# Memory attention of a hybrid decoder step: scores from x and a folded weight, one step ahead

## The chip, the cores and the metric

One Trainium2 chip, all 8 cores. Each core runs the same program on one of the 8 prompt sequences (2048 tokens) and on 16 of the 128 sample sequences (8 tokens each, 128 tokens together). The metric is the device time in microseconds of the slowest core; lower is better.

## What is computed

One layer of a decoder trunk. `h = RMSNorm(x)` feeds three branches, which are merged by gates and projected once more. The change touches branch M alone, the cross-attention into 256 memory tokens with 4 heads of width 256:

```
z = h @ w_in                                   # q of branch M: columns 8192 to 9215
k, v = split(rms_norm(mem, mem_norm_g) @ w_mem_kv)
s  = einsum('blhd,bmhd->bhlm', q, k) * 256 ** -0.5
p  = softmax(s)
om = einsum('bhlm,bmhd->blhd', p, v) * silu(mg)
y_mem = om @ w_mem_o
```

The prompt's k and v are computed in the kernel from its memory tokens; the sample sequences read theirs from a cache. k of the prompt is also an output of the kernel.

## The kernel before, in words

The whole of h stays on the chip, transposed, as `hT` (128 rows by 8 slices of the 1024 channels by 2176 tokens, bf16). Weights come as blocks of 128x4096 (1024 channels by 512 columns) into four slots `w`, loaded by GpSimd's DMA queue in a fixed order (`w_load`, L1494): block i+4 is asked for when the last matmul on block i is done. Tokens are taken in groups of 512 (four of the prompt) and one of 128 (the sample).

The stages follow one another on TensorE: convolution branch, its output projection with the gate (`pe_project(pe, 1)`, "projection 1", 40 groups of 16 matmuls), in which after every tenth group `pe_memkv` (L464) computes a quarter of k (`KT`) and v (`Vp`) of the prompt; then the memory stage `pe_mem` (L546); projection 2 of its result; the retention branch; the last projections and the output.

The memory stage has 16 steps i = 4h+g, one for head h and prompt group g. Every engine has its order of instructions written out by hand, with waits on semaphores between engines. Before the change, one step consists of

- scores (L565): for four blocks of 128 tokens, two matmuls of 256 columns, with q (`mq`, bf16, scaled by 1/16) as the stationary operand and `KT` moving, into banks 2 and 3;
- q of the next step (`pe_mq`, L503): 2 x 8 matmuls of 512 columns out of `hT`, evacuated by ScalarE (`act_mq`, L947);
- the gate of the next step, in halves e = 0 and 1 (`pe_mg`, L511): 8 matmuls of 512 columns each, then a tanh on ScalarE (L960) and a multiplication on VectorE (`dve_mg`, L1273);
- the softmax: two maxima on VectorE (L1293), four exponentials with sums on ScalarE (L990), a reciprocal (L1296) and four scalings (L1299) on VectorE;
- eight transposes of p on TensorE (L589), their copy by VectorE (L1306), four matmuls with v (L607), and the product with the gate on VectorE (L1330).

The steps of the sample lie between them: `pe_msq` (L537), once a head, makes q and the gate of the 128 sample tokens; `pe_quad` (L517) works off one load of the cache (two in steps g = 0 and 1, four in g = 3), with a softmax of its own (L1318, transposes L613) and a last product (L1324, transposes L621, in `pe_sfin`). A cache load (`ring_fill`, L1519) goes into one of four buffers once the quad that used it is done.

All projections of the stage (q, gate, sample q, sample gate) share banks 0 and 1 in turn: `pe_mproj` (L484) makes projection n wait until projection n-2 has been read out:

```
        mproj = []
        for i in range(16):
            mproj += [('q', (i, 0)), ('q', (i, 1)), ('g', (i, 0)), ('g', (i, 1))]
            if i % 4 == 0:
                mproj += [('sq', (i // 4,)), ('sg', (i // 4,))]
```

Most matmuls of the projections stand in one helper, `mm8` (L345), so the profile puts them all down to L346 and tells them apart by operands and shapes.

Of the kernel before, what the change touches and what calls it, by code (L numbers as in the profile page):

```python
# [139 lines left out]
def _program(numbers, final):  # L140
# [13 lines left out]
    wb = din("wb", [NBLK, 128, 4096])  # L154
# [13 lines left out]
    with contextlib.ExitStack() as es:  # L168
# [56 lines left out]
        mq_mm = tally("mq_mm"); mq_out = tally("mq_out"); mg_mm = tally("mg_mm"); mg_th = tally("mg_th"); mg_out = tally("mg_out")  # L225
# [54 lines left out]
        mq = [H(i * 512, 1024) for i in range(2)]  # L280
# [183 lines left out]
        def pe_memkv(pe, j):  # L464
# [5 lines left out]
            for x in range(2):  # L470
                n = j * 2 + x
                if n >= 2:
                    pe.wait_ge(*kv_stg.at(n - 2))
                o = bank[6 + x]
# [7 lines left out]


        def pe_mproj(pe, n):  # L484

            if n == 0:
                pe.wait_ge(*y_out.at(1, 39))
            elif n == 1:
                pe.wait_ge(*y_out.at(1, 38))
            else:  # L490
                kind, key = mproj[n - 2]
                pe.wait_ge(*{'q': mq_out, 'g': mg_out, 'sq': sq_out, 'sg': sgs_out}[kind].at(*key))
            return bank[n % 2]


        mproj = []
        for i in range(16):
            mproj += [('q', (i, 0)), ('q', (i, 1)), ('g', (i, 0)), ('g', (i, 1))]
            if i % 4 == 0:
                mproj += [('sq', (i // 4,)), ('sg', (i // 4,))]  # L500
        mnum = {key: n for n, key in enumerate(mproj)}

        def pe_mq(pe, i):  # L503
            h, g = i // 4, i % 4
            wait_w(pe, W_MEM + h)
            w = W(W_MEM + h)
            for d in range(2):
                o = pe_mproj(pe, mnum['q', (i, d)])
                mm8(pe, o[:], lambda k: w[:, k, d * 128:(d + 1) * 128], lambda k: hT[:, k, sl(g)]).then_inc(*mq_mm.up(i, d))

        def pe_mg(pe, i, e):  # L511
            h, g = i // 4, i % 4
            w = W(W_MEM + h)
            o = pe_mproj(pe, mnum['g', (i, e)])
            mm8(pe, o[:], lambda k: w[:, k, 256 + e * 128:256 + (e + 1) * 128], lambda k: hT[:, k, sl(g)]).then_inc(*mg_mm.up(i, e))
# [21 lines left out]
        def pe_msq(pe, h):  # L537
            w = W(W_MEM + h)
# [3 lines left out]
            ins.then_inc(*sq_mm.up(h))  # L542
            o = pe_mproj(pe, mnum['sg', (h,)])
            mm8(pe, o[:, 0:256], lambda k: hT[:, k, LP:NT], lambda k: w[:, k, 256:512]).then_inc(*sg_mm.up(h))

        def pe_mem(pe):  # L546
            pe_mq(pe, 0)
            pe_mg(pe, 0, 0)
            pe_mg(pe, 0, 1)
            pe_msq(pe, 0)  # L550
            for i in range(16):
                h, g = i // 4, i % 4
                if g == 0 and h > 0:
                    pe_sfin(pe, h - 1)

                pe.wait_ge(*mq_out.at(i, 1))
                if i == 0:
                    pe.wait_ge(*y_out.at(1, 39))
                    pe.wait_ge(*kv_sb.at(7))
                for x in range(2):  # L560
                    if i > 0:
                        pe.wait_ge(*at_exp.at(i - 1, 2 * x + 1))
                    for c in (2 * x, 2 * x + 1):
                        for d in range(2):
                            ins = pe.matmul(bank[2 + x][:, (c % 2) * 256:(c % 2) * 256 + 256], lhsT=mq[i % 2][:, d * 512 + c * 128:d * 512 + c * 128 + 128],  # L565
                                            rhs=KT[:, h * 2 + d, :], start=d == 0, stop=d == 1)
                    ins.then_inc(*at_mm.up(i, x))
                last = i == 15
# [3 lines left out]
                if not last:  # L572
                    pe_mq(pe, i + 1)
                    pe_mg(pe, i + 1, 0)
                if last:
                    pe_pgroup(pe, 2, 0)
                    pe_pgroup(pe, 2, 1)
                    pe_quad(pe, h, 6)
# [4 lines left out]
                if i > 0:  # L583
                    pe.wait_ge(*pt_out.at(i - 1))
                else:
                    pe.wait_ge(*kv_stg.at(6))
# [5 lines left out]
                if not last:  # L592
                    pe_mg(pe, i + 1, 1)
                    if g == 3:
                        pe_msq(pe, h + 1)
                    if g != 2:
                        pe_quad(pe, h, 2 * g)
                        pe_quad(pe, h, 2 * g + 1)
                else:
                    pe_quad(pe, h, 7)  # L600

                pe.wait_ge(*pt_out.at(i))
                for e in range(2):
                    if i > 0:
                        pe.wait_ge(*av_out.at(i - 1, e))
                    for m in range(2):
# [316 lines left out]
        def act_project(act, b, q0=0):  # L923
            if b == 1:
                act.wait_ge(*ob_cv.at(38))
            for q in range(q0, 40):
                if b == 1 and q == 2:
                    act.wait_ge(*ob_cv.at(39))
                act_pgroup(act, b, q)
                if b == 1 and q % 10 == 9:  # L930
# [16 lines left out]
        def act_mq(act, i):  # L947
            for d in range(2):
                act.wait_ge(*mq_mm.at(i, d))
                if i >= 2:  # L950
                    act.wait_ge(*at_mm.at(i - 2, 1))
                act.activation(out=mq[i % 2][:, d * 512:d * 512 + 512], in_=bank[mnum['q', (i, d)] % 2][:], func=AF.Copy, scale=1.0 / 16).then_inc(*mq_out.up(i, d))  # L952
# [9 lines left out]
        def act_msq(act, h):  # L962
# [6 lines left out]
            ins.then_inc(*sq_out.up(h))  # L969
            act.wait_ge(*sg_mm.at(h))  # L970
# [3 lines left out]

        def act_mem(act):
            act.wait_ge(*merged_first())
            act_mq(act, 0)
            act_mg(act, 0, 0)
            act_mg(act, 0, 1)
            act_msq(act, 0)  # L980
            for i in range(16):
# [3 lines left out]
                for c in range(4):  # L985
                    act.wait_ge(*at_max.at(i, c // 2))
                    if i >= 2:
                        act.wait_ge(*pt_tr.at(i - 2))
                        act.wait_ge(*at_p.at(i - 2, 3))
                    act.activation(out=mp[i % 2][:, c * 256:(c + 1) * 256], in_=bank[2 + c // 2][:, (c % 2) * 256:(c % 2) * 256 + 256], func=AF.Exp,  # L990
                                   bias=nmx[i % 2][:, c:c + 1], scale=1.0, accum_out=rdx[i % 2][:, c:c + 1]).then_inc(*at_exp.up(i, c))
                if i < 15:
                    act_mq(act, i + 1)
                    act_mg(act, i + 1, 0)
                    if g == 2:
                        act.wait_ge(*s_max.at(h))
                        act.activation(out=Ps, in_=bank[7][:, 0:256], func=AF.Exp, bias=nm_s, scale=1.0, accum_out=rd_s).then_inc(*s_exp.up(h))
                    act_mg(act, i + 1, 1)
                    if g == 3:
                        act_msq(act, h + 1)  # L1000
                else:
                    act.wait_ge(*o_nc.end())
# [3 lines left out]

        def merged_first():
            return y_out.at(1, 39)
# [272 lines left out]

        def dve_mem(dve):
            dve_mg(dve, 0, 0)
            dve_mg(dve, 0, 1)
# [606 lines left out]
```

## Time and profile before

| | us |
|---|---|
| median of 3 runs | 1243.52 (1243.4 to 1243.55) |
| the profiled execution's own time | 1244.66 |
| its span, slowest core (core 7) | 1243.1 |
| spans of the 8 cores | 1235.6 to 1243.1 |
| TensorE busy, of the span | 1180.8 (95%) |
| weight loads on TensorE | 612.0 (49%) |
| VectorE busy | 566.8 (46%) |
| ScalarE busy | 470.5 (38%) |
| GpSimd busy | 352.8 (28%) |

Busy time is the sum of the durations, overlaps counted once. A matmul's duration runs from its start to the modelled end of its result, so matmuls in a row overlap and their pace is read from start to start. The memory stage lies between 421 and 612 us of the span. In the rows below PE is TensorE's matmul, PEld its weight load, DVE VectorE, ACT ScalarE, POOL GpSimd.

### The profile page before, as it was taken

To read this page: it belongs to the slowest core of one execution; us is meant where nothing else is said; L and a number is where in the kernel's file an instruction comes from. 1 tells how busy PE (TensorE), PEld (TensorE's weight loads), DVE (VectorE), ACT (ScalarE), POOL (GpSimd) and SP (SyncE) were. 2 spreads that over 40 slices of the span, in tenths; PEclk is the share of its full clock that TensorE was granted. 3 is DMA by queue.
4 is the path that set the end of the run, shared out by engine and by line. 5 is a ranking of instruction groups with operands and counts; after the bars stand their busy time and mean duration, and the time that the engine had idled before them with its cause. 6 is when DMAs were issued, how large, how long until landed. Compare 5 with 4: busy or idle time off the path is not lost.

```text
span 1243.1 us, 22368 instructions; the slowest of 8 cores (1235.6 to 1243.1 us)
## 1 busy us (share of the span) xinstructions
PE 1180.8 (95%) x7438; PEld 612.0 (49%) x7438; DVE 566.8 (46%) x972; ACT 470.5 (38%) x1012; POOL 352.8 (28%) x456
## 2 busy tenths in 40 slices
PE   5789999999999999999899999999999999999997
PEld 2335444445554445445444445555555655544453
DVE  2674444442222254555321236666666575323335
ACT  2543322332222344443322225556565565422222
POOL 2452222221100011011133334434444353332231
PEclk9899999999999999999999999999999999999998
DMA  7535111111555456756411132527546547641225
GB/s 171 176 61 144 35 35 35 34 35 35 107 102 102 95 90 122 136 92 121 88 35 35 35 102 90 169 96 179 168 129 196 171 122 181 152 132 68 102 103 203
DMA packets 45757, 133.07 MB, mean 107 GB/s; under 512 B 5579, under 2 KB 8075, under 8 KB 40782
## 3 DMA queue, kind: packets, MB, share of 16 engines
q0 software_dynamic: 10080, 56.63, 25.4%
q1 hardware_dynamic: 35566, 75.02, 18.1%
q8 instruction: 62, 1.02, 0.3%
q14 instruction: 49, 0.40, 0.1%
HBM read 159.28 MB, written 28.98 MB: 151 GB/s over the span
## 4 chain that ended last, share of the span: by engine, by line
PE 85%; issue 4%; DVE 3%; ACT 3%; DMA 2%; POOL 2%; SPq 0%; DVEq 0%; ACTq 0%; POOLq 0%
PE bank L346 74%; PE bank L676 1%; DMA mgd<-xp 1%; PE bank L727 1%; PE bank L565 1%; DMA w<-wb 1%; PE bank L607 1%; PE bank L691 1%; PE bank L533 1%; ACT work L990 1%; POOL work L1660 1%; PE bank L589 1%; PE bank L656 1%; PE bank L701 1%; DVE mgd L1237 1%
## 5 line engine op out<-in xcount | busy, mean ns | idle before, releaser
L346 PE MATMUL bank<-hT,w 128*128 128x512 bf16 (+1 forms) x3520 | 689.7, 348 | 10.7 <-ACT work L952 4.5
L346 PEld LDWEIGHTS bank<-hT,w 128*128 128x128 bf16 x3520 | 314.3, 98 | 331.8 <-issue 23.9
L346 PE MATMUL bank<-ob,w 128*128 128x512 bf16 (+1 forms) x960 | 196.1, 347 | 2.6 <-DVE work L1458 1.6
L346 PEld LDWEIGHTS bank<-ob,w 128*128 128x128 bf16 x960 | 86.6, 98 | 92.9 <-issue 3.8
L346 PE MATMUL bank<-w,hT 128*128 128x512 bf16 (+1 forms) x576 | 128.9, 367 | 3.0 <-DVE work L1276 3.0
L945 ACT ACTIVATE work<-bank,hbg 128x512 f32<-128x512 f32 (+1 forms) x80 | 49.9, 623 | 184.4 <-PE bank L346 184.4
L1578 POOL TENSOR_TENSOR ob<-work 128x512 bf16<-128x512 f32 (+1 forms) x40 | 45.0, 1126 | 136.6 <-DVE work L1226 127.3
L346 PEld LDWEIGHTS bank<-w,hT 128*128 128x128 bf16 x576 | 55.1, 98 | 51.3 <-issue 3.6
L1634 POOL TENSOR_TENSOR work<-work 128x512 bf16<-128x512 f32 x32 | 40.6, 1269 | 121.3 <-DVE work L1370 121.3
L1500 POOL DMA_DIRECT2D w<-wb x36 | 21.1, 587 | 169.0 <-PE bank L346 159.7
L1267 DVE SCALAR_TENSOR_TENSOR mgd<-work,bank 128x512 bf16<-128x512 f32 (+1 forms) x40 | 23.7, 607 | 94.0 <-ACT work L945 94.0
L1622 POOL TENSOR_TENSOR mgd<-gaux,mgd 128x512 bf16<-128x512 f32 (+1 forms) x40 | 39.9, 1007 | 86.9 <-DVE gaux L1271 86.9
L1271 DVE SCALAR_TENSOR_TENSOR gaux<-work,bank 128x512 f32<-128x512 f32 (+1 forms) x40 | 23.5, 606 | 89.9 <-ACT work L945 89.9
L1458 DVE SCALAR_TENSOR_TENSOR work<-work,bank 128x512 f32<-128x512 f32 (+1 forms) x40 | 24.3, 608 | 87.8 <-ACT work L1126 86.0
L1418 DVE SCALAR_TENSOR_TENSOR work<-work,bank 128x512 f32<-128x512 f32 x64 | 43.7, 683 | 43.0 <-PE bank L727 43.0
L1706 POOL TENSOR_TENSOR mgd<-work,mgd 128x512 bf16<-128x512 f32 (+1 forms) x40 | 40.3, 1009 | 77.7 <-DVE work L1458 77.6
L893 ACT ACTIVATE work<-work,svec 128x512 f32<-128x512 f32 (+1 forms) x40 | 30.0, 749 | 85.6 <-DVE work L1201 85.6
L346 PE MATMUL bank<-work,mgd 128*128 128x512 bf16 x272 | 60.5, 379 | 0.0
L1357 DVE SCALAR_TENSOR_TENSOR work<-work,bank 128x512 f32<-128x512 f32 x60 | 41.1, 686 | 39.1 <-PE bank L676 21.2
L1201 DVE TENSOR_TENSOR work<-bank,work 128x512 f32<-128x512 f32 (+1 forms) x40 | 24.4, 610 | 67.8 <-PE bank L346 66.4
L1126 ACT ACTIVATE work<-bank,hbg 128x512 f32<-128x512 f32 (+1 forms) x40 | 24.8, 623 | 73.8 <-PE bank L346 72.2
L1040 ACT ACTIVATE work<-bank,work 128x256 bf16<-128x256 f32 x64 | 30.4, 474 | 48.6 <-PE bank L346 47.7
(160 smaller groups left out, 1380.9 us busy)
## 6 DMA issues: line engine op xcount, KB each, us to landing
w<-wb POOLq DMA_DIRECT2D x36, 1024.0 KB, 10.2
work<-sret SPq DMA_DIRECT2D x64, 256.0 KB, 4.0
nrs<-work SPq DMA_DIRECT2D x64, 256.0 KB, 3.0
mgd<-xp SPq DMA_DIRECT2D x16, 512.0 KB, 7.7
work<-cmk POOLq DMA_DIRECT2D x16, 512.0 KB, 8.9
work<-cmv POOLq DMA_DIRECT2D x16, 512.0 KB, 6.4
work<-xp SPq DMA_DIRECT2D x16, 512.0 KB, 5.3
yp<-work SPq DMA_DIRECT2D x16, 512.0 KB, 2.9
```

The source lines that it names most:

```text
L346: ins = pe.matmul(out, lhsT=lhs(k), rhs=rhs(k), start=k == 0, stop=k == 7)
L893: act.activation(out=v3(t_cv[i % 3][:, 0:n]), in_=cur, func=AF.Identity, bias=cbias[:, c:c + 1], scale=cw[:, 2, c:c + 1]).then_inc(*cv_out ...
L945: act.activation(out=t[:, 0:n], in_=pbank(b, q, 1)[:, 0:n], func=AF.Tanh, bias=hbg[:, col:col + 1], scale=0.5).then_inc(*gl_out.up(b, q))
L1040: act.activation(out=vtm[:, c, :], in_=bank[c][:, 0:256], func=AF.Copy, scale=kdecC[:, s // 4:s // 4 + 1]).then_inc(*v_out.up(s, c))
L1126: act.activation(out=u_gl[q % 4][:, 0:n], in_=bank[2 * (q % 2) + 1][:, 0:n], func=AF.Tanh, bias=hbg[:, c:c + 1], scale=0.5).then_inc(*gl_o ...
L1201: dve.tensor_tensor(out=cur, in0=v3(bank[(q + 1) % 6][:, 0:n]), in1=v3(t_cu[i % 2][:, 0:n]), op=ALU.mult).then_inc(*pre_out.up(i))
L1357: dve.scalar_tensor_tensor(out=S32[c % 2], in0=S32[1 - c % 2], scalar=CDC[h], in1=bank[4 + c % 2][:], op0=ALU.mult, op1=ALU.add).then_inc( ...
L1418: dve.scalar_tensor_tensor(out=Ss32[n % 6], in0=Ss32[n % 6], scalar=CDS[n // 16], in1=bank[7][:], op0=ALU.mult, op1=ALU.add).then_inc(*ss_ ...
L1578: pool.tensor_tensor(out=ob[:, c, sl(g)], in0=t_cv[i % 3][:, 0:n], in1=t_th[i % 3][:, 0:n], op=ALU.mult).then_inc(*ob_cv.up(i))
L1622: pool.tensor_tensor(out=m, in0=t_y2[q % 2][:, 0:n], in1=m, op=ALU.add).then_inc(*merged.up(b, q))
L1634: pool.tensor_tensor(out=dst[:, 0:512], in0=tmp[0], in1=tmp[1], op=ALU.subtract).then_inc(*r_rot.up(s, x, 0))
L1706: pool.tensor_tensor(out=m, in0=u_y[q % 4][:, 0:n], in1=m, op=ALU.add).then_inc(*merged.up(0, q))
```

## The change

The product q k^T is taken in another order: with Wq the 1024x256 weight of a head, `s = h (Wq K^T)`. The folded weight F = Wq K^T / 16 (1024x256, `fk`) is computed on the chip once a head, and the scores are then eight matmuls over the channels with `hT` as stationary operand and F moving. The prompt's q is no longer computed; the sample's still is, from the same weight block. A new input `wqt`, the transposed Wq, four blocks of 128x2048, is loaded into two buffers (`wqT`), each 512 KB in bf16. F of head 0 is made inside projection 1 (groups 20, 22, 24, 26), the others in the steps listed by `fks`. The scores of step i+1 are computed at the start of step i, and the orders of all engines are rewritten for it.

```diff
+                if b == 1 and q in (20, 22, 24, 26):
+                    r = (q - 20) // 2
+                    if r == 0:
+                        pe.wait_ge(*wqt_in[0].at(0))
+                    pe.wait_ge(*(kv_stg.at(2 + r) if r < 2 else fk_out.at(0, r - 2)))
+                    pe_fk(pe, 0, r, bank[6 + r % 2])
...
+        def pe_fk(pe, h, r, o):
+            for x in range(2):
+                k = 2 * r + x
+                for d in range(2):
+                    ins = pe.matmul(o[:, x * 256:x * 256 + 256], lhsT=wqT[h % 2][:, d, k * 128:(k + 1) * 128], rhs=KT[:, h * 2 + d, :], start=d == 0, stop=d == 1)
+            ins.then_inc(*fk_mm.up(h, r))
...
+        def fks(i):
+            return [(1, 0), (1, 1)] if i == 0 else [((i + 5) // 4, (i + 1) % 4)] if i < 11 else []
+        mproj = [('g', (0, 0)), ('g', (0, 1)), ('sq', (0,)), ('sg', (0,))]
+        for i in range(15):
+            if i % 4 == 3:
+                mproj += [('sq', (i // 4 + 1,)), ('g', (i + 1, 0)), ('sg', (i // 4 + 1,))]
+            else:
+                mproj += [('g', (i + 1, 0))]
+            mproj += [('fk', n) for n in fks(i)] + [('g', (i + 1, 1))]
...
+        def pe_score(pe, i):
+            h, g = i // 4, i % 4
+            if i == 0:
+                pe.wait_ge(*y_out.at(1, 38))
+            if g == 0:
+                pe.wait_ge(*fk_out.at(h, 3))
+            for x in range(2):
+                if i > 0:
+                    pe.wait_ge(*at_exp.at(i - 1, 2 * x + 1))
+                for c in (2 * x, 2 * x + 1):
+                    ins = mm8(pe, bank[2 + x][:, (c % 2) * 256:(c % 2) * 256 + 256], lambda k: hT[:, k, g * 512 + c * 128:g * 512 + (c + 1) * 128],
+                              lambda k: fk[h % 2][:, k, :])
+                ins.then_inc(*at_mm.up(i, x))
...
         def pe_mem(pe):
-            pe_mq(pe, 0)
             pe_mg(pe, 0, 0)
+            pe_score(pe, 0)
             pe_mg(pe, 0, 1)
             pe_msq(pe, 0)
+            pe_msg(pe, 0)
             for i in range(16):
...
+                if not last:
+                    pe_score(pe, i + 1)
                 if g == 3:
                     pe_quad(pe, h, 4)
                     pe_quad(pe, h, 5)
+                    if not last:
+                        pe_msq(pe, h + 1)
                 pe.wait_ge(*at_p.at(i, 3))
...
                 ins.then_inc(*pt_tr.up(i))
                 if not last:
-                    pe_mg(pe, i + 1, 1)
+                    pe_mg(pe, i + 1, 0)
+                else:
+                    pe_pgroup(pe, 2, 0)
+                if g != 2:
+                    pe_quad(pe, h, 2 * g)
+                    pe_quad(pe, h, 2 * g + 1)
+                if g == 3 and not last:
+                    pe_msg(pe, h + 1)
                 pe.wait_ge(*pt_out.at(i))
...
                     ins.then_inc(*av_mm.up(i, e))
+                for hn, r in fks(i):
+                    if r == 0:
+                        pe.wait_ge(*wqt_in[hn % 2].at(hn))
+                    pe_fk(pe, hn, r, pe_mproj(pe, mnum['fk', (hn, r)]))
+                if not last:
+                    pe_mg(pe, i + 1, 1)
+                else:
+                    pe_pgroup(pe, 2, 1)
```

ScalarE in a step: the four exponentials of i+1, (sample q), tanh of gate half 0 of i+1, (the sample's exponential, the sample gate), one copy of F of 512 columns, tanh of half 1. VectorE:

```diff
                 if i < 15:
-                    dve_mg(dve, i + 1, 0)
+                    dve_max(dve, i + 1)
                 dve.wait_ge(*pt_tr.at(i))
...
                 dve.tensor_copy(out=mpt[i % 2], in_=bankh[6]).then_inc(*pt_out.up(i))
                 if i < 15:
-                    dve_mg(dve, i + 1, 1)
+                    dve_p(dve, i + 1)
+                    dve_mg(dve, i + 1, 0)
                     if g == 3:
                         dve_msg(dve, h + 1)
...
+                if i < 15:
+                    dve_mg(dve, i + 1, 1)
```

(`dve_max` is the two maxima, `dve_p` the reciprocal and the four scalings; the products with the gate stand between half 0 and half 1.) GpSimd, in the loop over the quarters j of projection 1 and in that over the steps:

```diff
             for j in range(4):
+                if j == 3:
+                    pool.wait_ge(*kv_mm.at(7))
+                    pool.wait_ge(*o_nc.end())
+                    wqt_load(pool, 1)
                 w_load(pool, W_P1 + 2 * j + NSLOT)
                 w_load(pool, W_KV + 2 * j + NSLOT)
                 if j == 0:
...
+                    pool.wait_ge(*o_nc.end())
+                    wqt_load(pool, 0)
                 ring_fill(pool, j)
...
+                if i == 0 or i == 3:
+                    pool.wait_ge(*fk_mm.at(i // 3, 3))
+                    wqt_load(pool, i // 3 + 2)
```

`kv_mm.at(7)` is the last matmul of projection 1, `o_nc` the two stores of the convolution state, `fk_mm.at(h, 3)` the last matmul of F of head h.

## Rows read from the trace of the kernel before

**Rows 1.** The page: the busy time of each engine.
```profile
PE 1180.8 (95%) x7438; PEld 612.0 (49%) x7438; DVE 566.8 (46%) x972; ACT 470.5 (38%) x1012; POOL 352.8 (28%) x456
```

**Rows 2.** Windows (busy us and count, clock, DMA share, GB/s): projection 1, memory, projection 2.
```profile
255.00:421.00 166.00, 166.00 (x952) 84.92 (x950) 45.90 (x77) 39.26 (x66) 16.75 (x30) 1.00 0.37 72
421.00:612.00 191.00, 175.85 (x1230) 89.14 (x1227) 94.88 (x222) 76.80 (x219) 18.93 (x35) 1.00 0.63 116
612.00:745.00 133.00, 130.09 (x750) 65.05 (x750) 29.81 (x53) 29.84 (x52) 47.34 (x50) 1.00 0.24 54
```

**Rows 3.** Waits of TensorE from 420 to 616 us: us in total, times, longest.
```profile
PE bank L346 <- ACT work L952: 4.5, 9, 1.2
PE bank L613 <- DVE work L1318: 3.6, 4, 0.9
PE bank L346 <- DVE work L1276: 3.0, 4, 0.8
PE bank L607 <- DVE work L1306: 1.7, 5, 0.8
PE bank L533 <- DVE work L1337: 1.4, 4, 0.5
PE bank L346 <- DVE ob L1330: 0.8, 1, 0.8
PE bank L621 <- DVE work L1324: 0.5, 1, 0.5
```

**Rows 4.** Timeline of TensorE, step 3: start, us, line, operands, count.
```profile
464.82 5.35 PE L346 MATMUL bank<-hT,w 128*128 128x512 bf16 x24
470.01 0.61 PE L589 MATMUL bank<-idb,work 128*128 128x128 bf16 x8
470.45 2.78 PE L346 MATMUL bank<-hT,w 128*128 128x512 bf16 x24
474.03 1.03 PE L346 MATMUL bank<-w,hT 128*128 128x256 bf16 x8 [0.79 <-DVE work L1276]
474.99 0.62 PE L533 MATMUL bank<-work 128*32 128x256 bf16 x16
```

**Rows 5.** Timeline of TensorE in projection 1: the first quarter of k and what follows.
```profile
318.52 3.66 PE L346 MATMUL bank<-work,w 128*128 128x256 bf16 x32
322.01 1.89 PE L346 MATMUL bank<-ob,w 128*128 128x512 bf16 x8
```

**Rows 6.** The instructions of the score line L565 (ns, min/median/max).
```profile
L565 PEld LDWEIGHTS bank<-work x128: 95/98/98, 430.1 to 600.2; 128*128 128x128 bf16 x128
L565 PE MATMUL bank<-work x128: 269/272/273, 430.2 to 600.3; 128*128 128x256 bf16 x128
```

**Rows 7.** Groups of ScalarE and VectorE from 420 to 616 us.
```profile
L990 ACT ACTIVATE work<-bank,work 128x256 bf16<-128x256 f32 x64 | 29.5, 472 | 41.5 <-DVE work L1293 41.4
L960 ACT ACTIVATE work<-bank 128x512 f32<-128x512 f32 x32 | 19.1, 597 | 45.1 <-PE bank L346 45.1
L952 ACT ACTIVATE work<-bank 128x512 bf16<-128x512 f32 x32 | 18.7, 604 | 7.4 <-PE bank L346 6.7
...
L1276 DVE SCALAR_TENSOR_TENSOR work<-work,bank 128x512 f32<-128x512 f32 x32 | 22.0, 688 | 53.9 <-ACT work L960 53.9
L1293 DVE TENSOR_REDUCE work<-bank 128x2 f32<-128x512 f32 x32 | 20.5, 682 | 0.2
L1299 DVE TENSOR_SCALAR work<-work 128x256 bf16<-128x256 bf16 x64 | 14.0, 282 | 1.9 <-DVE work L1296 0.3
```

**Rows 8.** Timeline of GpSimd: a weight block asked for in projection 1.
```profile
352.14 0.53 POOL L1500 DMA_DIRECT2D w<-wb  x1 [26.57 <-PE bank L346]
```

**Rows 9.** Time to landing of cache loads: that issued at 421.9, and two after 465.2.
```profile
DMA to landing us min/median/max: 15.1/15.1/15.1
...
DMA to landing us min/median/max: 9.0/9.9/10.8
```

**Rows 10.** Window of the 14 us from the end of projection 1.
```profile
421.00:435.00 14.00, 13.04 (x80) 6.81 (x77) 3.61 (x6) 6.72 (x16) 1.05 (x2) 1.00 0.99 200
```

More of the change, by code:

```diff
@@ L513, in pe_mg @@
             w = W(W_MEM + h)
+            if g == 0 and e == 0:
+                wait_w(pe, W_MEM + h)
             o = pe_mproj(pe, mnum['g', (i, e)])
@@ L542, in pe_msq, with pe_msg @@
             ins.then_inc(*sq_mm.up(h))
+        def pe_msg(pe, h):
+            w = W(W_MEM + h)
             o = pe_mproj(pe, mnum['sg', (h,)])
             mm8(pe, o[:, 0:256], lambda k: hT[:, k, LP:NT], lambda k: w[:, k, 256:512]).then_inc(*sg_mm.up(h))
+        def pe_score(pe, i):
[11 more added lines that the diff above has]
+                ins.then_inc(*at_mm.up(i, x))
         def pe_mem(pe):
-            pe_mq(pe, 0)
             pe_mg(pe, 0, 0)
+            pe_score(pe, 0)
             pe_mg(pe, 0, 1)
             pe_msq(pe, 0)
+            pe_msg(pe, 0)
             for i in range(16):
                 h, g = i // 4, i % 4
+                last = i == 15
                 if g == 0 and h > 0:
                     pe_sfin(pe, h - 1)
[L556 to L568, printed above, removed]
+                if not last:
+                    pe_score(pe, i + 1)
                 if g == 3:
@@ L929, in act_project @@
                 act_pgroup(act, b, q)
+                if b == 1 and q in (20, 22, 24, 26):
+                    act_fk(act, 0, (q - 20) // 2, bank[6 + (q - 20) // 2 % 2])
                 if b == 1 and q % 10 == 9:
@@ L945, in act_pgroup, with act_fk @@
             act.activation(out=t[:, 0:n], in_=pbank(b, q, 1)[:, 0:n], func=AF.Tanh, bias=hbg[:, col:col + 1], scale=0.5).then_inc(*gl_out.up(b, q))
[L947 to L952, printed above, removed]
+        def act_fk(act, h, r, o):
+            act.wait_ge(*fk_mm.at(h, r))
+            act.activation(out=fk[h % 2][:, 2 * r:2 * r + 2, :].rearrange("p k m -> p (k m)"), in_=o[:], func=AF.Copy, scale=1.0 / 16).then_inc(*fk_out.up(h, r))
         def act_mg(act, i, e):
@@ L984, in act_mem @@
                     act_sfin(act, h - 1)
[L985 to L991, printed above, removed]
                 if i < 15:
-                    act_mq(act, i + 1)
+                    act_exps(act, i + 1)
+                    if g == 3:
+                        act_msq(act, h + 1)
                     act_mg(act, i + 1, 0)
@@ L997, in act_mem @@
                         act.activation(out=Ps, in_=bank[7][:, 0:256], func=AF.Exp, bias=nm_s, scale=1.0, accum_out=rd_s).then_inc(*s_exp.up(h))
+                    if g == 3:
+                        act_msg(act, h + 1)
+                    for hn, r in fks(i):
+                        act_fk(act, hn, r, bank[mnum['fk', (hn, r)] % 2])
                     act_mg(act, i + 1, 1)
-                    if g == 3:
-                        act_msq(act, h + 1)
                 else:
-                    act.wait_ge(*o_nc.end())
                     act_pgroup(act, 2, 0)
@@ L1280, in dve_msg, with dve_max, dve_p @@
             dve.scalar_tensor_tensor(out=gs[h % 2], in0=gs[h % 2], scalar=1.0, in1=bank[mnum['sg', (h,)] % 2][:, 0:256], op0=ALU.add, op1=ALU.mult).then_inc(*sgs_out.up(h))
+        def dve_max(dve, i):
+            for x in range(2):
+                dve.wait_ge(*at_mm.at(i, x))
+                if i >= 2:
+                    dve.wait_ge(*at_exp.at(i - 2, 3))
+                dve.tensor_reduce(out=nmx[i % 2][:, x * 2:x * 2 + 2], in_=bank[2 + x][:].rearrange("p (c m) -> p c m", c=2), axis=AX.X, op=ALU.max,
+                                  negate=True).then_inc(*at_max.up(i, x))
+        def dve_p(dve, i):
+            P = mp[i % 2]
+            dve.wait_ge(*at_exp.at(i, 3))
+            dve.reciprocal(out=rdx[i % 2], in_=rdx[i % 2]).then_inc(*at_rec.up(i))
+            dve.wait_ge(*at_rec.at(i))
+            for c in range(4):
+                dve.tensor_scalar(out=P[:, c * 256:(c + 1) * 256], in0=P[:, c * 256:(c + 1) * 256], scalar1=rdx[i % 2][:, c:c + 1], scalar2=0.5,
+                                  op0=ALU.mult, op1=ALU.mult).then_inc(*at_p.up(i, c))
         def dve_mem(dve):
             dve_mg(dve, 0, 0)
+            dve_max(dve, 0)
+            dve_p(dve, 0)
             dve_mg(dve, 0, 1)
@@ L1604, in gpsimd, with wqt_load @@
             pool_last(pool)
+        def wqt_load(pool, h):
+            pool.dma_start(out=wqT[h % 2].rearrange("p d k -> p (d k)"), in_=wqt[h]).then_inc(*wqt_in[h % 2].dma(h))
         def pool_xrstd(pool, t):
```

85 lines of the change are left out of this document (29 added, 56 removed).

## The prediction

> **What bounds the kernel now.** I read the page first: TensorE is busy for 95% of the span, no other engine for more than 46% [rows 1]. So a microsecond counts if TensorE issues less or waits less, and hardly otherwise. The windows by stage come next [rows 2]. In projection 1 TensorE is busy for all of its 166 us. In the memory stage it has 175.85 of 191 us; about 15 us stand open. Its clock is granted in full (1.00, the 2.4 GHz level) in all three stages, VectorE and ScalarE are at half load or under, the DMA share is 0.63. The list of waits then says what fills the open time [rows 3]: 15.5 us in 28 waits, the largest for ScalarE's copy of q (4.5), the next for the sample's softmax behind the gate product on VectorE (3.6), for a projection bank held by that product (3.0), and for the copy of the transposes (1.7). None waits for a DMA.
>
> **Paces.** Durations of matmuls overlap, so I go from start to start. 24 matmuls of 512 columns take 470.01 - 464.82 = 5.19 us, 0.216 each; eight transposes 0.44; the sample gate (8 of 256 columns) 0.96 [rows 4]. 32 matmuls of 256 columns, each with new weights, take 322.01 - 318.52 = 3.49 us, 0.109 each [rows 5]. A matmul of 256 columns lasts 0.272 [rows 6]; what it has beyond its pace, 0.163, is drain, which a wait brings to light and a run hides. A handover between engines: in step 3 the second gate half starts at 470.45 and has issued after 8 x 0.216, drains 0.16, then come tanh 0.60 and product 0.69 [rows 7]; together 473.63, and the waiting gate of the sample starts at 474.03 [rows 4]. Three handovers, 0.13 each.
>
> **Term 1, matmuls.** Removed: q, 16 steps x 16 x 0.216 = 55.4 us, and the old scores, 16 x 8 x 0.109 = 14.0. Added: scores over the 1024 channels, 16 x 32 x 0.109 = 55.9, and F, 64 x 0.109 = 7.0, of which 1.75 falls into projection 1 and has no cover there. Sum: **-6.5 us**. The run of 32 in [rows 5] is the nearest row: same columns, same weight size, eight accumulated, half a bank each. From below the pace can hardly fall; from above, a weight load that hides behind nothing costs its 0.098 [rows 6] on top, 0.207 in all.
> On this the row shows loads of 0.098 inside a pace of 0.109, so they do overlap with the matmul before. The Trainium skill ("TensorE: Matmul & The Clock Gate", section "Measured speedup vs the span model") says that a weight load overlaps running matmuls only when it goes to another row group; here all use the full array. By that rule term 1 would be a loss; it is worked out as rival C.
>
> **Term 2, old waits.** The 15.5 us [rows 3] come with 28 drains of 0.163, 4.6 us: **-20.1 us** if all go. Why they should: the wait for q has lost its cause. The softmax of step i+1 now starts with its scores at the head of step i and is wanted only at the transposes of the next step. The sample's transposes wait behind the second gate half (1.73 us of TensorE), its last product has the two final quads, the v matmuls and a gate half behind it. From the other side, waits for the projection banks and the copy (3.0, 1.7, 0.8, 0.5 in 11 waits, with drains 7.8 [rows 3]) depend on the order alone and could stay: then -12.3. I take the whole, since the walk below finds the new ones separately.
>
> **Term 3, new waits.** A step from the start of its scores: scores until 3.49, transposes 3.93, gate half 0 5.66. VectorE: second maximum from 3.49 + 0.16 + 0.13 until 4.46 0.68 [rows 7], copy of the transposes, as wide, until some 5.2, so the v matmuls at 5.66 or later don't wait. ScalarE: the last two exponentials after 4.59, 0.47 each, until 5.5. VectorE then takes reciprocal and four scalings (14.0 / 64 = 0.22 each, with the reciprocal about 1.2) until 6.85, while tanh is done by 6.55. The product ends at 7.54, and bank and TensorE meet at 7.67. TensorE has quads (about 0.56), v (4 x 0.216) and F (0.44) before half 1, and arrives at 7.5, or at 6.97 in steps g = 2, which have no quads. Half 1 shares the bank of half 0 whenever one projection (F) lies between. So 0.7 in three steps, 0.1 in six others; g = 3 arrives later, and from step 11 on there is no F: 2.7 us. Before step 0 the sample gate arrives at 7.85 and finds its bank at 9.4, since the softmax of step 0 stands ahead of the product on VectorE: 1.6. In step 0, with two parts of F, 0.7. In step 15, 0.4 before projection 2's first group. Sum: **+5.4 us**.
>
> **Edits at nothing.** ScalarE loses 32 copies of 0.60 and gets 16 for F [rows 7]: it isn't the bound, and where TensorE waits for such a copy two projections lie between. In projection 1 its busy time is 39 of 166 us [rows 2]. GpSimd issues four loads more, 0.53 each [rows 8]. At the first quarter they stand behind the stores of the state; weights and cache loads queue behind them, and GpSimd stood idle 26.6 us before its next request [rows 8]. At the fourth, GpSimd waits for the end of projection 1, and behind it are two weight blocks (wanted from step 8 on) and a cache load (wanted in step 1, 26 us later). The wait on F of head 1 (step 3) is met in step 2. SP's queue is passed by nothing.
> DMA: F of head 1 wants its block 17 us after the stage begins. The page's nearest loads land after 9.0 to 15.1 us [rows 9], and then 3.5 MiB are under way, 18 us at the 200 GB/s of [rows 10]: nothing to 1 us, I take 0. Over the stage 116 GB/s x 191 us is 22.2 MB, with 1.6 MB more in 170 us 140 GB/s, under the 200 shown. The tight place is a change of head: the cache load freed 4.1 us into step g = 3 is wanted at 11.7 + 5.8 = 17.5 us; issued by 4.8, with 10.8 to land, it is there at 15.6. Cover 1.9 us; if it goes, rival B.
>
> **Sum.** -6.5 - 20.1 + 5.4 = -21.2 us. The profiled execution took 1244.66 (span 1243.1 and 1.6 around it) and becomes 1223.5; the median of the runs is 1.1 lower, so 1243.52 - 21.2 = **1222.3**. Bounds of this case: no new waits, 1243.5 - 26.6 = 1217; old waits as in the second reading, 1243.5 - 6.5 - 12.3 + 5.4 = 1230.
>
> **Rivals.** A, the two projection banks take over: VectorE now does the softmax between transposes and gate product, and any slip makes half 1 wait. For it: that product already costs 3.0 us, 0.8 at the longest. Against: the walk has only 0.1 in most steps. With the longest wait shown, 1.2 [rows 3], in all 16 steps it is 19 in place of 5.4: 1236; at 1.7 a step the gain is gone within 0.2% (2.5 us, about what a measurement of this kernel can tell from no change). B, loads late at the three changes of head: with 15.1 to land they come 2.4 us late: 7 us, 1229. Against: no wait for a DMA in [rows 3]. C, the change **ends slower** because weight loads no longer hide in the new 576 matmuls of 256 columns, wherever long runs read both `hT` and F. It decides from (21.2 + 2.5) / 576 = 0.041 above 0.109, a pace of 0.150. With the whole load in the open, 576 x 0.098 = 56 us: 1279. That is the overlap rule of the Trainium skill cited above; the run of 32 in [rows 5] contradicts it here, and for it is only that no such run has `hT` as weights for 32 matmuls. D, the step ahead is in name only: the next scores overwrite banks that the exponentials must have left. They have by 5.5, the scores come at 9.4: a cover of 3.9 us, so it is folded into A.
>
> **How the numbers follow.** The forecast 0.69, its own range 1217 to 1230. A short of no change 0.13, B 0.06, A or a mild C that ends within 0.2% 0.05, C 0.07. The likeliest gives 1222.3. The range 1217 to 1236 takes in the forecast, B and most of A, and leaves out some 2 in 10. Faster 0.69 + 0.13 + 0.06 = 0.88, same 0.05, slower 0.07.
>
> **What would show it.** Memory stage near 170 us with TensorE's recorded idle time near 5, the waits for L952, for the sample's softmax and its last product gone, one wait left, for the gate product, largest in steps g = 2 and before step 0. Scores of 32 in 3.5 us; F 0.44 a part, and projection 1 longer by 1.8 us and still without a gap. I am wrong if the scores take over 4 us, if the recorded idle time stays over 10, or if quads wait for a DMA.

## The result and the profile after

The changed kernel takes 1225.6 us (median of 4 runs, 1224.8 at the least) against 1243.5 before: ratio 0.9854, 95% interval 0.9841 to 0.9867, 17.9 us less where 21.2 were forecast. One of the four, at 1263.8 us, shows the cores of one die at a lower clock from end to end, as single executions of several kernels here do; the ratios leave such executions out, and the median of the other three is 1225.4. The profiled execution took 1225.79 us, its span is 1224.3 on core 3; the cores span 1217.1 to 1224.3.

The page's busy line, to be set beside [rows 1]:

```profile
PE 1171.4 (96%) x7630; PEld 631.3 (52%) x7630; DVE 568.7 (46%) x972; ACT 464.2 (38%) x996; POOL 354.5 (29%) x460
```

192 matmuls more and 9 us less of busy time. The windows of projection 1 and the memory stage, for [rows 2]:

```profile
255.00:422.80 167.80, 167.80 (x968) 86.54 (x967) 45.86 (x76) 41.52 (x71) 17.14 (x31) 1.00 0.40 74
422.80:594.00 171.20, 163.92 (x1406) 106.82 (x1405) 96.35 (x221) 67.06 (x199) 20.87 (x39) 1.00 0.81 139
```

The memory stage went from 191 to 171.2 us, and what it leaves open from 15.2 to 7.3; projection 1 took 1.8 us more and is still without a gap. The DMA share of the stage rose from 0.63 to 0.81. The waits of TensorE from 420 to 600 us, core 3, for [rows 3]:

```profile
PE bank L347 <- DVE work L1308: 4.1, 4, 1.7
PE bank L548 <- DVE work L1379: 1.9, 1, 1.9
PE bank L548 <- DMA work<-cmk: 0.8, 2, 0.5
PE bank L347 <- ACT work L979: 0.4, 1, 0.4
```

28 waits became 8. The wait for the copy of q is gone, as are those for the sample's softmax, its last product and the copy of the transposes. L1308 is the gate product, L1379 the sample's copy before its middle quads, L979 the copy of F, and `cmk` a load of the sample's cache. TensorE's timeline shows how the work of one step stands, here from the sample gate before step 0 on:

```profile
431.40 1.03 PE L347 MATMUL bank<-w,hT 128*128 128x256 bf16 x8 [1.75 <-DVE work L1308]
432.27 3.66 PE L347 MATMUL bank<-work,hT 128*128 128x256 bf16 x32
435.76 0.61 PE L606 MATMUL bank<-idb,work 128*128 128x128 bf16 x8
...
440.90 1.89 PE L347 MATMUL bank<-hT,w 128*128 128x512 bf16 x8 [0.40 <-ACT work L979]
...
458.63 0.60 PE L497 MATMUL bank<-work 128*128 128x256 bf16 x4
459.86 1.89 PE L347 MATMUL bank<-hT,w 128*128 128x512 bf16 x8 [0.63 <-DVE work L1308]
```

The scores (32 matmuls, `work,hT`) take 435.76 - 432.27 = 3.49 us, the pace of 0.109 of [rows 5]. And step 15, the last of the stage:

```profile
581.83 0.28 PE L641 MATMUL bank<-idb,work 128*128 128x128 bf16 x2
584.05 0.62 PE L548 MATMUL bank<-work 128*32 128x256 bf16 x16 [1.95 <-DVE work L1379]
```

In step 15 no scores stand ahead of the middle quads, so TensorE wants VectorE's copy 1.95 us before it is there.

**The cores differ.** From the first transposes of the state's tails in projection 1 to the last transposes of the stage every core took about 311.1 us before (core 7: 301.0 to 612.1). After, cores 0, 2, 4 and 6 take 292.0 to 292.1, core 1 292.5, core 3 293.2, cores 5 and 7 293.8. So the first four, which I call the quiet cores, gain 19.0, core 3 17.9, cores 5 and 7 17.3. Core 3 is the one with two waits for cache loads (0.8 us and two drains of 0.163). On core 5 (and 7 likewise) the windows show the granted clock behind the wait of step 15:

```profile
576.00:582.00 6.00, 4.05 (x34) 1.91 (x32) 4.29 (x14) 2.41 (x8) 0.53 (x1) 1.00 0.23 25
582.00:586.00 4.00, 4.00 (x21) 1.78 (x18) 0.69 (x1) 0.00 (x0) 0.00 (x0) 0.57 0.95 190
```

and its timeline the matmuls in it:

```profile
581.49 0.62 PE L548 MATMUL bank<-work 128*32 128x256 bf16 x16 [1.95 <-DVE work L1379]
582.04 0.71 PE L606 MATMUL bank<-idb,work 128*128 128x128 bf16 x8
582.54 3.53 PE L347 MATMUL bank<-ob,w 128*128 128x512 bf16 x8
585.90 1.89 PE L347 MATMUL bank<-hT,w 128*128 128x512 bf16 x8
```

Eight matmuls of 512 columns take 585.90 - 582.54 = 3.36 us in place of 1.73: a window mean of 0.57, near 0.5, the 1.2 GHz level, and 1.6 us lost. All cores gain 1 us more behind the stage, where the wait for the last v product has gone; from the last matmul group of the retention states to the end they take 0.7 us more (184.0 before, 184.7 after on core 7), which no run explains.

### The profile page after: what moved, and what is told of

It reads as the page before. It is cut to its first block, busy times and chain, and to the rows that moved or that the text cites. A ratio compares the mean times of both kernels' runs of the same rounds, so it can differ in the third digit from the quotient of the medians.

```text
span 1224.3 us, 22673 instructions; the slowest of 8 cores (1217.1 to 1224.3 us)
## 1 busy us (share of the span) xinstructions
PE 1171.4 (96%) x7630; PEld 631.3 (52%) x7630; DVE 568.7 (46%) x972; ACT 464.2 (38%) x996; POOL 354.5 (29%) x460
## 4 chain that ended last, share of the span: by engine, by line
PE 84%; DMA 5%; issue 3%; DVE 3%; POOL 2%; ACT 2%; SPq 0%; DVEq 0%; POOLq 0%; ACTq 0%
PE bank L347 75%; DMA work<-cmk 3%; PE bank L704 1%; PE bank L755 1%; DMA mgd<-xp 1%; DMA w<-wb 1%; PE bank L719 1%; PE bank L627 1%; POOL work L1715 1%; PE bank L684 1%; PE bank L729 1%; PE bank L548 1%; DVE mgd L1269 1%; PE bank L690 1%; PE bank L746 1%
## 5 line engine op out<-in xcount | busy, mean ns | idle before, releaser
L347 PE MATMUL bank<-hT,w 128*128 128x512 bf16 (+1 forms) x3264 | 633.8, 346 | 8.9 <-DVE hT L1273 3.6
L347 PEld LDWEIGHTS bank<-hT,w 128*128 128x128 bf16 x3264 | 289.4, 98 | 299.7 <-issue 19.2
L975 ACT ACTIVATE work<-bank,hbg 128x512 f32<-128x512 f32 (+1 forms) x80 | 50.1, 626 | 188.2 <-PE bank L347 188.2
L347 PE MATMUL bank<-work,hT 128*128 128x256 bf16 x512 | 58.5, 273 | 0.0
L347 PEld LDWEIGHTS bank<-work,hT 128*128 128x128 bf16 x512 | 49.9, 98 | 7.6
## 6 DMA issues: line engine op xcount, KB each, us to landing
w<-wb POOLq DMA_DIRECT2D x36, 1024.0 KB, 10.7
```

Of the source, the lines that this page charges most:

```text
L347: ins = pe.matmul(out, lhsT=lhs(k), rhs=rhs(k), start=k == 0, stop=k == 7)
L975: act.activation(out=t[:, 0:n], in_=pbank(b, q, 1)[:, 0:n], func=AF.Tanh, bias=hbg[:, col:col + 1], scale=0.5).then_inc(*gl_out.up(b, q))
```

## The experiments

Four theories were to be told apart. Mine: the gain is 6.5 us of matmuls and the rest waits that disappear because the scores come a step early. Rivals: the fold does it by itself; the order does it by itself; the new loads take part of it back. Each run is set beside the kernel before on the same chip; differences between two experiments are of medians from different chips, where the kernel before took 1243.5 to 1244.0. Edits are shown against the changed kernel.

**The order alone (e_order).** q stays, F and its loads go, the scores move one step ahead:

```diff
+        mproj = [('q', (0, 0)), ('q', (0, 1)), ('g', (0, 0)), ('q', (1, 0)), ('q', (1, 1)), ('g', (0, 1)), ('sq', (0,)), ('sg', (0,))]
...
-                for hn, r in fks(i):
-                    ...
+                if i < 14:
+                    pe_mq(pe, i + 2)
```

> One part of the change alone: q is computed and kept as before, F and its loads are left out, but the scores of step i+1 are computed at the head of step i, with q of step i+2 made where F was. Theory 'two thirds of the gain are waits': the matmul work is that of before, the 20 us of old waits go and some 5 to 8 of new ones come: 12 to 15 us under the kernel before, 1229 to 1232; the fold is worth the other 6.5. Rival 'the fold is what frees TensorE (no copy of q to wait for)': the wait for ScalarE's copy of q stays at 4 us or more, and the gain is under 8 us. Rival 'the order is all': as fast as the changed kernel, within 2 us.

Measured: 1240.16 us, ratio 0.9972 (0.9961 to 0.9983). Only 3.5 us, so my theory missed by far. The rival 'the order is all' is out too. But the rival 'the fold frees TensorE' missed too in its reason: the wait for the copy of q is down to one. The waits (core 5, 415 to 620 us):

```profile
PE bank L535 <- DVE work L1371: 5.2, 4, 1.9
PE bank L617 <- DVE work L1336: 3.5, 4, 0.9
PE bank L346 <- ACT work L968: 1.7, 1, 1.7
PE bank L596 <- ACT ob L1036: 0.8, 3, 0.3
PE bank L346 <- DVE work L1300: 0.7, 1, 0.7
PE bank L629 <- DVE work L1348: 0.5, 1, 0.5
```

L1371 is the sample's copy before the middle quads, L1336 the copy of the transposes. VectorE works at both while TensorE does the new scores, and these take only 0.87 us here, where the changed kernel's take 3.49.

Waits are not all. Behind the wait of 1.89 us in step 15, 7 of the 8 cores show a stretch near clock 0.50, here core 5:

```profile
597.12 0.62 PE L535 MATMUL bank<-work 128*32 128x256 bf16 x16 [1.89 <-DVE work L1371]
597.67 0.87 PE L596 MATMUL bank<-idb,work 128*128 128x128 bf16 x8
598.33 3.36 PE L346 MATMUL bank<-ob,w 128*128 128x512 bf16 x8
```

From that wait to the next quads core 5 takes 6.23 us and core 7, the one without the stretch, 4.55. So the slowest core loses 1.7 us to the clock, and without it the order alone would have gained some 5 (an estimate from these two cores).

**The fold alone (e_fold, e_fold_b).** F replaces q, but a step's scores, softmax and transposes stay in the step:

```diff
-                if not last:
-                    pe_score(pe, i + 1)
+                pe_score(pe, i)
...
+                for hn, r in fks(i):
+                    ...
+                if not last:
+                    pe_mg(pe, i + 1, 0)
```

> The other part alone: F replaces q, but scores, softmax and transposes of a step stay in one step, in the order of before. Theory 'the cover was q': 6.5 us of matmuls go, but between scores and transposes TensorE has only one gate half (1.73) and F (0.44) to do against a softmax of about 3.4 us, so it waits 1 to 1.5 us in every step, 16 to 24 us in all, in place of the old 4.5 for the copy of q: 1243 to 1252, no gain or slower than before. Rival 'the fold gains by itself': 1235 to 1238.

Measured: 1257.8 us, ratio 1.0106 (1.0088 to 1.0124): slower than before by 14 us, past the expected end. It ran a second time, for a trace:

> The folded form in the old order once more, for a trace of an undisturbed execution: 1256 to 1258 us; the 30 us over the changed kernel are waits of TensorE in the memory stage, over 1.3 us in each of the 16 steps, nearly all for VectorE's scaling before the transposes or its copy behind them.

Its two executions took 1258.7 and 1274.0 us (ratio 1.0183, 1.0126 to 1.024, on these two); the trace is of the first. The waits on core 3:

```profile
PE bank L609 <- DVE work L1322: 20.4, 14, 2.0
PE bank L637 <- DVE work L1350: 5.2, 4, 1.3
PE bank L347 <- DVE work L1302: 3.1, 4, 0.8
PE bank L347 <- ACT work L975: 2.1, 1, 2.1
...
```

L609 are the transposes, L1322 the scaling of p: 1.5 us in 14 of the 16 steps. L637 are the sample's transposes behind their softmax. So q was not only work; its 3.46 us a step hid the softmax. Taking 6.5 us of matmuls away there costs 14.

All waits of this core come to 32.9 us in 26, with drains 37.1, which is 17.0 more than the 20.1 before; less 6.5 of matmuls that is 10.5. Cores 2 and 5 took just that in the stretch measured above, 321.6 and 321.5 us against 311.1 and 311.0. Core 3 took 326.8: behind three of its waits (2.11, 1.99 and 1.97 us) the matmuls run near half pace, for instance

```profile
580.78 0.80 PE L609 MATMUL bank<-idb,work 128*128 128x128 bf16 x8 [1.99 <-DVE work L1322]
581.38 3.42 PE L347 MATMUL bank<-hT,w 128*128 128x512 bf16 x8
```

so 10.5 of the loss are the lost cover and some 5 the clock behind the waits that it left. The 30 us over the changed kernel are thus not waits alone.

**The order alone, placed anew (e_order2).** To see whether the cover or the fold itself is what counts, other work was put where the long scores stand:

```diff
+                if i < 14:
+                    pe_mq(pe, i + 2, (0,))
                 pe.wait_ge(*pt_out.at(i))
...
+                if g == 3:
+                    pe_quad(pe, h, 4)
+                    pe_quad(pe, h, 5)
```

> The kernel with q kept and the scores one step ahead, placed anew: the first half of q stands before the v matmuls (3.5 us of gate and q between the transposes and them), the two middle quads behind transposes and gate half, and step 15 issues a group of projection 2 before its quads. The first kernel of this kind gained 3.5 us of the 12 to 15 expected, and waited 5.1 us for the sample's copy before the middle quads, 3.5 for the copy of the transposes. Theory 'what the long scores of the folded form give is cover, and other work in their place gives it too': these 8.6 us and 8 drains of 0.163 go, 1229 to 1232, and the fold is then worth some 7 us by its matmuls. Rival 'the order of VectorE is what delays': the waits move to other places, total waits stay over 10 us, 1236 to 1240.

Measured: 1236.07 us, ratio 0.9937 (0.9924 to 0.9951): 4 us over the end of the theory's range, at the edge of the rival's 1236 to 1240. The waits on core 7:

```profile
PE bank L346 <- DVE work L1303: 5.3, 7, 1.2
PE bank L346 <- ACT work L971: 1.7, 1, 1.7
PE bank L535 <- DMA work<-cmk: 1.4, 2, 0.8
PE bank L620 <- DVE work L1339: 0.9, 1, 0.9
...
```

The two waits of e_order are gone but for 0.9, so other work does give cover there. But 4.6 us have come back as waits for the gate product's bank, and all waits are still 10.6, as the rival said: with q, four projections a step pass through two banks. The folded scores pass through neither. Of the 4 us over e_order some 1.7 are the slow stretch behind step 15, which no core shows here. No other placing of q was tried, so 1236 need not be the best that the kernel with q can do.

**Step 15 (e_last).** Against the changed kernel, which ran again as the mark:

> The changed kernel once more, as the mark for the three that follow on the same chip. Both theories: 1225.6 us, some 18 us under the kernel before. In its trace, on every core: 4.1 us of waits for the gate product and 1.9 for the sample's copy in step 15; on some cores matmuls of 0.43 us pace right behind that last wait.

It took 1225.39 us (1225.01 to 1226.47).

```diff
-                if g == 3:
+                if g == 3 and not last:
                     pe_quad(pe, h, 4)
                     pe_quad(pe, h, 5)
...
                 else:
-                    pe_pgroup(pe, 2, 0)
+                    wait_w(pe, W_P2)
+                    pe_pgroup(pe, 2, 1)
+                    pe_quad(pe, h, 4)
+                    pe_quad(pe, h, 5)
```

> Only step 15 changes: transposes and the second group of projection 2 are issued before the quads, the first group at the end. Theory 'step 15 has lost its cover': the wait of 1.95 us before the quads goes on every core, and on the cores that showed the clock at its lower level right behind it the 1.7 us of slow matmuls go too; slowest core 2 to 3.8 us faster, 1222 to 1223.5. Rival 'the wait only moves' (to the bank of the last gate product, or to the sum on GpSimd): under 0.5 us gained. Rival 'the low clock comes by chance and not from this gap': the gap goes, 2 us gained on all cores, and stretches of 0.43 us pace appear elsewhere in the stage.

Measured: 1222.41 us (ratio to before 0.983, 0.9816 to 0.9843), 3.0 under the mark, as the first theory said. The wait is gone on all 8 cores, and no core has a window of low clock in the stage.

**F behind the scores (e_fkfirst).**

```diff
                 if not last:
                     pe_score(pe, i + 1)
+                    if i > 0:
+                        pe_fks(pe, i)
...
-                for hn, r in fks(i):
-                    ...
+                if i == 0:
+                    pe_fks(pe, i)
```

> From step 1 on, the part of F is made right behind the scores and not between the two gate halves, so that the second half no longer needs the bank of the first at once. Theory 'one projection between two gate halves makes the wait': the waits for the gate product in steps 2, 6 and 10 (0.63, 0.92, 0.80 us, with drains 2.8) and the small ones of under 0.1 go, the one before step 0 (1.75) stays; 2.5 to 3 us faster than the changed kernel, 1222.5 to 1223. Rival 'VectorE is the bound there, not the bank': the wait moves to the sample's transposes at the end of those steps, gain under 1 us.

Measured: 1221.63 us (0.982, 0.9807 to 0.9834), 3.8 under the mark, more than the 2.5 to 3 expected. The waits on core 7:

```profile
PE bank L549 <- DVE work L1392: 1.9, 1, 1.9
PE bank L347 <- DVE work L1321: 1.7, 1, 1.7
PE bank L347 <- ACT work L986: 1.0, 3, 0.4
```

The waits for the gate product inside the steps went; new are two of 0.29 us for the copy of F before the first gate half in steps 3 and 7 (the third in that line, 0.4 in step 0, is the old one). No core waits for a cache load any more. In the stretch from the state's tails to the end of the stage the quiet cores take 289.4 us against some 292.0 in the mark, a gain of 2.6 as expected; core 3, which waits for loads in the mark (1.1 us), takes 289.7 against 293.6, a gain of 3.9. So the surplus on the slowest core goes with its waits for loads, though no run changed these alone.

**Both, and the start of the stage (e_both, e_best).**

> Both edits together. If they touch separate waits the gains add: 4.5 to 6.5 us under the changed kernel, 1219 to 1221, some 1.9% under the kernel before. Rival 'loads of the cache become the bound once the steps are shorter' (they already make TensorE wait 0.2 to 0.8 us on two cores): waits for DMA of over 2 us appear on the slowest core and the sum of the gains falls short by as much.

Measured: 1219.83 us (0.9807, 0.9794 to 0.982), 5.6 under the mark where the single gains add to 6.8. A cache load is waited for on one core, 0.3 us; the rival is out. On the quiet cores the gains do add (2.1 and 2.6 singly, 4.8 together); what falls short is what the slowest core had on top of them, its waits for loads and the slow stretch, which can go only once. Then the gate of the sample's first head into step 0:

```diff
             pe_msq(pe, 0)
-            pe_msg(pe, 0)
...
-                if g == 3 and not last:
-                    pe_msg(pe, h + 1)
+                if g == 3 and not last or i == 0:
+                    pe_msg(pe, (i + 1) // 4)
```

> Both edits that helped, and the gate of the sample's first head moved from before step 0 into it, as in the other heads. The wait of 1.75 us before step 0 with its drain goes, its softmax is covered by the scores of step 1: 1.5 to 1.9 us under the kernel with the two edits (1219.8), so 1218.0 to 1218.3. Rival 'the copy of F or the gate half in step 0 waits in its place' (three projections of step 0 come closer): under 0.7 us gained.

Measured: **1217.63 us** (0.979, 0.9777 to 0.9804), 2.2 under the kernel with two edits, 26 under the kernel before, and the fastest here. All that TensorE still waits for in the stage, core 5:

```profile
PE bank L347 <- ACT work L987: 1.0, 3, 0.4
PE bank L549 <- DMA work<-cmk: 0.2, 1, 0.2
```

**The loads (e_nowqt).**

```diff
-                if i == 0 or i == 3:
-                    pool.wait_ge(*fk_mm.at(i // 3, 3))
-                    wqt_load(pool, i // 3 + 2)
```

> The changed kernel without the loads of the folded weight's source for heads 2 and 3; their F is made from the blocks of heads 0 and 1, so the attention scores of heads 2 and 3 are other numbers, with the same instructions otherwise. Theory 'the loads of the cache are late because the same bytes come in less time, the new loads add little': the cache loads still land after a median of over 10 us (12 on the slow cores, 7 before the change), time within 0.5 us of the changed kernel. Rival 'the new loads are what holds the queue up': median back under 9 us, no wait for DMA on any core, and the slowest core 1 to 2 us faster.

Measured: 1225.85 us (1225.73 to 1226.22), the changed kernel's time. Yet the waits for loads are gone but for 0.3 us on core 3; the slowest core of the trace is now core 1, which has the slow stretch behind step 15. Median time to landing of the cache loads, from the least to the greatest of the 8 cores:

| kernel | us |
|---|---|
| before | 7.1 to 8.7 |
| changed | 9.5 to 12.1 |
| without two of its loads (e_nowqt) | 9.5 to 10.9 |
| order alone, no F (e_order) | 9.1 to 11.0 |

So most of the delay stays without the two loads. Nor does it need the shorter stage, as the theory has it: e_order loads nothing for F and is only 3.5 us faster than the kernel before. What e_order shares with the changed kernel is the order. GpSimd's requests in step 3, before (core 7) and after (core 3), each with the landing of its second pair:

```profile
465.22 1.05 POOL L1526 DMA_DIRECT2D work<-cmk  x2 [3.60 <-PE bank L533]
475.96 1.05 POOL L1526 DMA_DIRECT2D work<-cmk  x2 [9.68 <-PE bank L533]
DMA to landing us min/median/max: 5.0/6.0/7.0
```

```profile
466.24 1.05 POOL L1568 DMA_DIRECT2D work<-cmk  x2 [3.42 <-PE bank L548]
469.96 1.06 POOL L1568 DMA_DIRECT2D work<-cmk  x2 [2.14 <-PE bank L548]
DMA to landing us min/median/max: 17.3/18.2/19.2
```

The middle and the last quads of a head now stand 3.7 us apart in place of 10.7, so their buffers come free together and four loads are asked for almost at once. In e_order the two pairs are 3.7 us apart as well, and the second lands after 13.1 to 15.6 us on core 5. The new loads add to it: without the one between the two pairs the second lands after 12.8 to 15.4 us (e_nowqt, core 1). No run moved the requests alone.

**The gap (e_gap).** Is the low clock tied to the wait of step 15?

```diff
+                    if h == 3:
+                        for n in range(4):
+                            dve.tensor_reduce(out=ssb[:, 40 + n:41 + n], in_=gaux[:, 0:512], axis=AX.X, op=ALU.max, negate=True)
```

> The changed kernel with four maxima of 128x512 more on VectorE (some 2.6 us) ahead of the sample's copy of the last head, on which TensorE waits in step 15: the gap of 1.95 us becomes some 4.5. Theory 'the granted clock falls behind this gap, by chance at 1.95 us and surely at a longer one': on all or nearly all 8 cores a stretch of clock 0.5 (the 1.2 GHz level) follows it, and the time is 2.6 us of gap and up to 1.7 us of slow matmuls over the changed kernel's 1225.4: 1228.5 to 1230. Rival 'the two cores had a low clock for another reason': clock 1.00 behind the gap on most cores, 1228.

Measured: 1230.8 us, from a single execution, 0.8 over the expected range and 5.4 over the mark for 2.4 of gap. On all 8 cores the wait is 4.3 us and there is a stretch at or near clock 0.50. Core 7, from the idle stretch into the slow one, windows and timeline:

```profile
583.00:586.00 3.00, 0.20 (x3) 0.03 (x1) 3.00 (x6) 0.60 (x1) 0.53 (x1) 1.00 0.35 46
586.00:588.00 2.00, 0.48 (x12) 0.45 (x16) 1.27 (x4) 0.00 (x0) 0.00 (x0) 0.77 1.02 205
588.00:590.00 2.00, 2.00 (x22) 1.22 (x15) 0.29 (x1) 0.00 (x0) 0.00 (x0) 0.50 1.05 221
```

```profile
587.52 1.05 PE L548 MATMUL bank<-work 128*32 128x256 bf16 x16 [4.32 <-DVE work L1382]
588.50 1.03 PE L606 MATMUL bank<-idb,work 128*128 128x128 bf16 x8
589.32 2.48 PE L347 MATMUL bank<-ob,w 128*128 128x512 bf16 x8
```

From that wait to the next quads core 7 takes 5.94 us, and core 3 of the changed kernel, at full clock, 4.56: 1.4 us for the clock. Its waits for cache loads are 0.7 longer than on that core; with the gap that is 4.5 of the 5.4.

With the wait of 1.95 us before the middle quads of step 15 it was 5 of 32 core traces (the changed kernel twice, e_nowqt, e_fkfirst), without that wait 0 of 24 (e_last, e_both, e_best), with 4.3 us it is 8 of 8. That the low clock belongs to this wait is shown. Its length is not all that counts: in e_order the same wait, of 1.89 us, has it in 7 of 8, with waits of 0.87 and 0.46 us in the 6 us before it, and no run tells whether these are why. A load on DMA is not needed: behind the waits of 1.99 and 1.97 us in e_fold_b the DMA share is 0.04 or less in the slow windows of core 3.

## Why the prediction was right, and where it missed

The direction, the stage and the time (1222.3 forecast, 1225.6 measured, range 1217 to 1236) held. Of its three signs of being wrong one came: quads waited for DMA.

- **Term 1, matmuls, -6.5**: held. 32 score matmuls take 3.49 us, a part of F 0.44, projection 1 is 1.8 us longer. Rival C is out: `hT` as weights gives the same pace as [rows 5]. The rule of the Trainium skill ("TensorE: Matmul & The Clock Gate") that a weight load overlaps only a matmul of another row group stands in the section "The mechanism", of the part on packing small matmuls, and not in the one that the prediction names. For these full-size matmuls it is not what this trace shows: 32 full loads of 0.098 sit inside 32 paces of 0.109. The same section also lets a load run ahead when it goes to the background weight buffer, which would fit; no run here can tell.
- **Term 2, old waits, -20.1**: the waits went but for those for the gate product's bank, which term 3 counts anew. The reason was half of the story. The early scores alone don't free these waits (e_order: 3.5 us), nor does the fold (e_fold: 14 us slower). The long scores are cover that needs no projection bank and no copy by ScalarE, and the look-ahead is what puts the softmax under it. The two parts alone add to +11 us, together they give -18.
- **Term 3, new waits, +5.4**: this is the step that missed, by 2.0. The gate product costs 4.1 and four drains, 4.8, where 2.7 + 1.6 were forecast; step 0 costs 0.4 and a drain where 0.7 were; so those were sized well. The 0.4 before projection 2's first group did not come. What did come in step 15 is the wait for the sample's copy, 1.95 and a drain, 2.1, which was priced at nothing. Term 2 let the old waits for this copy (1.4 in 4, [rows 3]) go without a reason of their own. In three heads they went, since 3.49 us of scores stand ahead of the middle quads; in the last head there are none. On the quiet cores new waits are 6.4 us and six drains, 7.4. With terms 1 and 2 that makes -19.2; those cores gained 20.0 in and right behind the stage, 0.8 more than the terms give.
- **The clock**: not in the forecast at all. 1.6 us behind that same wait, on 2 of 8 cores.
- **DMA, priced at nothing**: 0.8 us and two drains on core 3, the slowest. The forecast's nearest rows, 9.0 to 15.1 us [rows 9], were taken as they stood, though the new order brings the requests together; the first load of the stage landed after 21.9, the others after up to 19.2. Of the two waits one, 0.49 in step 5, is for the second pair asked for in step 3. The other, 0.35 in step 12, is at a change of head, just where rival B put it: the load asked for at 548.8 was taken to need 10.8 us and needed 12.8. Rival B was thus right in kind, at one change of three, and took 0.35 where it said 2.4.
- **Edits at nothing** on ScalarE and GpSimd: held; no wait names them but the 0.4 in step 0.

The slowest core is thus 3, by its DMA waits, with 5 and 7 behind it by the clock. From -21.2 the quiet cores are 1.2 short, the DMA waits of core 3 take 1.1 more and the unexplained end 0.7: together 3.0 of the 3.3 us between forecast and result.

## What to carry to other kernels

Price an algebraic fold by what its matmuls leave covered, not by their number: ask which banks and which evacuations the old and the new form pass through, and what stands between each softmax and its reader. The first and last turn of a software pipeline lack the cover of the others; walk them by themselves, here they and one bank conflict were worth 8 us more (1225.4 to 1217.6). A new order of the matmuls is also a new order of the loads that refill their buffers: look at how far apart the requests now stand before you take a time to landing from the old trace.

## What the runs showed that I had not expected

Behind a wait of 1.95 us, TensorE's granted clock fell to the 1.2 GHz level on some cores and not on others that ran the same instructions; a wait of 1.75 us before step 0, in the same traces and three more kernels, never brought it. Behind the wait of 1.95 us it fell 0.6 to 0.9 us after TensorE had started again. With the wait of 4.3 us it fell on all eight, on six of them while TensorE still stood idle and on two 0.7 to 0.8 us after it had started. A wait near 2 us can thus cost its length and, on some cores, 1.6 us more. And the cache loads' time to landing rose from 7.1 to 12.1 us in the median on core 7, and e_order, with the requests as close together and none of the new loads, already has 9.1 to 11.0 by core.
